# New order tables for five engines, and new PSUM banks, in a two-layer streaming encoder

## The chip, the cores and the metric

The kernel runs on all 8 cores of one Trainium2 chip (cores 0 to 3 are one die, 4 to 7 the other). All cores run the same program, each on its own share of the batch: one prompt of 2048 rows and 4 sample sequences of 16 rows. The metric is the device time in microseconds of the slowest core.

## The reference, cut to what matters

One inference step goes through two layers, with D_MODEL = 1024. Layer 0 mixes banded attention with a gated delta rule. Layer 1 takes trailing means over 2, 4, 8 and 16 positions.

```python
def ab_layer(h, norm_g, w_in, ..., w_out, cache_k, cache_v, s0, conv_hist, pos0):
    z = rms_norm(h, norm_g) @ w_in
    a_q, a_k, a_v, a_g, b_qkv, b_g, b_beta, b_alpha = split_cols(z, AB_WIDTHS)
    ...                                       # per-head RMS norm of q and k
    o_a = o_a.reshape(Bn, T, A_WIDTH) * jax.nn.silu(a_g)      # banded attention with sinks
    c, new_hist = causal_conv(b_qkv, conv_hist, conv_w)       # 4 taps, then SiLU
    ...                                       # l2 norm of bq, bk; beta, g
    o_b, s_new = gated_delta_rule(bq, bk, bv, beta, g, s0.astype(f32), chunk)
    o_b = rms_norm(o_b, o_norm).astype(h.dtype).reshape(Bn, T, B_WIDTH) * jax.nn.silu(b_g)
    y = h + jnp.concatenate([o_a, o_b], axis=-1) @ w_out

def pool_layer(h, norm_g, w_in, w_grp, scale, w_out, hist, pos0):
    z = rms_norm(h, norm_g) @ w_in
    u, gate = z[..., :C_WIDTH], z[..., C_WIDTH:]
    ...                                       # trailing means of u, minus u, by group
    mixed = jnp.einsum('btgc,gcd->btgd', pooled.reshape(Bn, T, POOL_GROUPS, C_GROUP), w_grp.astype(f32))
    mixed = (mixed.reshape(Bn, T, C_WIDTH) * scale.astype(f32)).astype(h.dtype)
    y = h + (mixed * jax.nn.silu(gate)) @ w_out
```

The outputs are both results and the last rows or states of every mixer.

## The kernel before, in words

The rows of a core are cut into 17 tiles: tile 0 holds the 64 sample rows, tiles 1 to 16 hold 128 prompt rows each. Units are tile 0 alone (unit 0) and then pairs of tiles (units 1 to 8). Layer 1 counts its tiles by q; its q = 0 is tile 1, and the sample comes last.

Each of the five engines has a program that is a list of small items, written out by hand-made tables: ORDER_PE (TensorE, 799 items), ORDER_ACT (ScalarE, 741), ORDER_DVE (VectorE, 725), ORDER_POOL (GpSimd, 177) and ORDER_SP (the DMA queue of SyncE, 172). An item is a name with its indices, and in ORDER_PE also the PSUM bank or banks it writes, behind a colon. `home` holds these banks for all engines. An engine issues its items strictly in the order of its table; each item waits by itself, on semaphores, for its operands and for the buffers that it overwrites, and whatever stands behind a waiting item on that engine waits too.

```python
        home = dict(order(ORDER_PE))
...
            for (name, *at), _ in order(ORDER_PE):
                mine[name](*at)
```

The items that matter here:

- Layer 0. NB.t transposes and scales the normalised tile t. PC.u.c.j is a projection for the convolution (L621, or L597 in unit 0); CA.u.c.j its taps (ScalarE L1076, VectorE L1316), CB.u.c.j its SiLU. PQ.t and PK.t project q and k, v (L602). L1.u, LR.u.m, LX.u.m, LC1.u and LC2.u solve the triangular system of a unit by levels m = 2 to 32 (L781, L793, L808, L813); POOL's part of L1.u is L1729. DT.u.j transposes the convolved k and q of a unit, which SP's RI.u.0 to RI.u.2 load back from memory. SA, SB carry the delta rule's state. O.t.n is a half of the output projection of tile t (TensorE L944, VectorE L1553); on SP it stores the half row block to hd (L1933), waits for that store, and loads the residual of the next tile (L1907, t_hx<-xp).
- Weights of layer 1. POOL's WL.0 to WL.3 load the four blocks u0, u1, g0 and g1 (L1773), each behind the last use of the layer-0 weights in its place. WL.4 loads wgrp (m) and the two halves of woc (o0, o1), behind the last gate projection; WL.6 loads the small band matrices.
- Layer 1. SP's E1.0 waits until layer 0's buffers are free and then loads the first three row blocks from hd (L1944, t_EA<-hd); later blocks are loaded one by one, behind the store of a result. ScalarE's E1.q squares a block (L1245), POOL's E1.q finishes the norm, ScalarE's EN.q scales it (L1250), E2.q transposes it (L953), EU.q.n and EG.q.n project (L602, L597), EP.q.n takes the means (L987), EM.q.n is the per-group map (L1009), EO.q.n the output projection (L602).

The lines behind WL.4, E1.0 and O.t.n:

```python
                elif part == 4:
                    e.wait_ge(pe_g, n_g(last, 1))
                    e.dma_start(out=Wab[:, 24576:26624], in_=wgrp).then_inc(ld_w1["m"], 16)
                    for n in range(2):
...
                h_in(0)
                h_in(1)
                h_in(2)
...
                if t + 1 < NTL:
                    e.wait_ge(st_h[n], 16 * (t + 1))
                    res_in(t + 1, n)
```

Of the kernel before, what the change touches and what calls it, by code (L numbers as in the profile page):

```python
# [2099 lines left out]
```

## Time and profile before

| | |
|---|---|
| median of 3 runs | 875.85 us (875.53 to 878.69) |
| profiled execution, span of the slowest core (core 4) | 877.6 us |
| span of the fastest core (core 6) | 846.6 us |
| TensorE busy on core 4 | 708.1 us (81%) |
| VectorE | 585.7 us (67%) |
| ScalarE | 496.9 us (57%) |
| GpSimd | 225.5 us (26%) |
| moved by DMA on core 4 | 87.83 MB |

The span runs from the first to the last instruction of a core; the profiled execution's own time is that of its slowest core, 877.6 us, and lies between the runs. Busy shares are averages over stages: the weights' arrival up to some 40 us, layer 0 up to some 510 us, layer 1 behind it, with the last tiles of layer 0's mixer B running beside layer 1's first.

### The profile page before, as it was taken

To read this page: it belongs to the slowest core of one execution; us is meant where nothing else is said; L and a number is where in the kernel's file an instruction comes from. 1 tells how busy PE (TensorE), PEld (TensorE's weight loads), DVE (VectorE), ACT (ScalarE), POOL (GpSimd) and SP (SyncE) were. 2 spreads that over 40 slices of the span, in tenths; PEclk is the share of its full clock that TensorE was granted. 3 is DMA by queue.
4 is the path that set the end of the run, shared out by engine and by line. 5 is a ranking of instruction groups with operands and counts; after the bars stand their busy time and mean duration, and the time that the engine had idled before them with its cause. 6 is when DMAs were issued, how large, how long until landed. Compare 5 with 4: busy or idle time off the path is not lost.

```text
span 877.6 us, 25690 instructions; the slowest of 8 cores (846.6 to 877.6 us)
## 1 busy us (share of the span) xinstructions
PE 708.1 (81%) x8524; PEld 500.5 (57%) x8611; DVE 585.7 (67%) x1336; ACT 496.9 (57%) x983; POOL 225.5 (26%) x287
## 2 busy tenths in 40 slices
...
GB/s 158 194 172 59 58 36 61 142 161 38 63 79 44 73 50 63 55 38 74 27 73 200 144 168 200 121 117 122 110 133 134 134 80 76 144 74 96 121 65 48
DMA packets 39829, 87.83 MB, mean 100 GB/s; under 512 B 7503, under 2 KB 12879, under 8 KB 37910
## 3 DMA queue, kind: packets, MB, share of 16 engines
...
## 4 chain that ended last, share of the span: by engine, by line
PE 49%; DVE 17%; issue 13%; DMA 11%; ACT 5%; POOL 2%; DVEq 1%; SPq 1%; ACTq 0%; POOLq 0%
PE psb L602 15%; PE psb L597 7%; DVE t_EA L1316 7%; PE psb L621 6%; PE psb L944 4%; DMA hd<-t_hx 4%; DMA t_Wab<-wab 4%; DMA t_EA<-hd 3%; PE psb L793 2%; DVE t_EA L1324 2%; PE psb L1009 1%; PE psb L752 1%; PE psb L808 1%; PE psb L953 1%; PE psb L813 1%
## 5 line engine op out<-in xcount | busy, mean ns | idle before, releaser
L602 PE MATMUL psb<-t_Wab,t_EA 128*128 128x512 bf16 (+3 forms) x775 | 173.6, 371 | 21.1 <-DMA t_Wab<-wab 4.8
L1316 DVE SCALAR_TENSOR_TENSOR t_EA<-psb,t_par,t_EA 128x256 f32<-128x256 f32 x288 | 136.0, 481 | 38.8 <-ACT t_EA L1076 17.7
L597 PE MATMUL psb<-t_EA,t_Wab 128*128 128x128 bf16 (+1 forms) x2272 | 134.0, 217 | 5.2 <-DVE t_gA L1365 1.5
L597 PEld LDWEIGHTS psb<-t_EA,t_Wab 128*128 128x128 bf16 x2272 | 126.1, 98 | 10.0 <-issue 7.5
L602 PEld LDWEIGHTS psb<-t_Wab,t_EA 128*128 128x128 bf16 (+1 forms) x816 | 77.6, 101 | 94.0 <-issue 27.8
L621 PE MATMUL psb<-t_EA,t_Wab 128*128 128x259 bf16 x768 | 116.2, 304 | 11.0 <-DVE t_EA L1316 3.1
L621 PEld LDWEIGHTS psb<-t_EA,t_Wab 128*128 128x128 bf16 x768 | 78.3, 108 | 38.0 <-issue 19.0
L1076 ACT ACTIVATE t_EA<-psb,t_par 128x256 f32<-128x256 f32 x96 | 45.0, 472 | 41.2 <-PE psb L621 41.0
L1657 POOL TENSOR_TENSOR t_r<-t_r,t_half 128x10 f32<-128x10 f32 (+1 forms) x17 | 34.0, 2003 | 131.0 <-DVE t_r L1331 131.0
L1083 ACT ACTIVATE t_EA<-t_EA 128x256 f32<-128x256 f32 (+1 forms) x108 | 42.1, 396 | 28.0 <-DVE t_EA L1316 11.2
L1124 ACT ACTIVATE t_EA<-psb,t_negM 128x512 bf16<-128x512 f32 (+2 forms) x72 | 45.9, 653 | 16.4 <-PE psb L679 16.0
L1743 POOL TENSOR_TENSOR t_Sm<-t_Sm,t_EE 128x512 f32<-128x512 f32 x15 | 15.7, 1046 | 138.9 <-ACT t_Sbf L1212 138.7
L1586 DVE SCALAR_TENSOR_TENSOR t_EA<-psb,t_scale_h,t_EA 128x128 bf16<-128x128 f32 (+1 forms) x136 | 37.3, 338 | 17.3 <-PE psb L1009 17.3
L1591 DVE TENSOR_TENSOR t_EA<-psb,t_EA 128x512 f32<-128x512 f32 (+1 forms) x34 | 23.4, 689 | 35.2 <-PE psb L602 35.2
L1575 DVE SCALAR_TENSOR_TENSOR t_EA<-t_tg,psb 128x512 bf16<-128x512 f32 (+1 forms) x34 | 22.7, 668 | 34.9 <-ACT t_tg L1275 34.8
L1259 ACT ACTIVATE t_EA<-psb 128x512 bf16<-128x512 f32 (+1 forms) x34 | 20.2, 595 | 44.6 <-PE psb L602 37.1
L1553 DVE TENSOR_TENSOR t_hx<-psb,t_hx 128x512 f32<-128x512 f32 (+1 forms) x34 | 23.3, 686 | 31.3 <-PE psb L944 19.0
L1476 DVE TENSOR_TENSOR t_R<-psb,t_cb 128x512 bf16<-128x512 f32 (+1 forms) x43 | 28.5, 663 | 20.6 <-PE psb L793 20.6
L1324 DVE SCALAR_TENSOR_TENSOR t_EA<-t_EA 128x256 bf16<-128x256 f32 x84 | 36.6, 457 | 1.9 <-ACT t_EA L1083 1.5
L1275 ACT ACTIVATE t_tg<-psb 128x512 f32<-128x512 f32 (+1 forms) x34 | 19.7, 583 | 31.9 <-PE psb L597 31.8
L1664 POOL TENSOR_SCALAR t_rst<-t_st 128x1 f32<-128x1 f32 (+1 forms) x17 | 3.8, 223 | 128.8 <-ACT t_EA L1245 128.4
L1300 DVE TENSOR_TENSOR t_EA<-psb,t_par 128x1024 bf16<-128x1024 bf16 (+1 forms) x17 | 20.0, 1188 | 24.5 <-PE psb L590 24.3
...
## 6 DMA issues: line engine op xcount, KB each, us to landing
...
```

Of the source, the lines that this page charges most:

```text
L597: i = e.matmul(bank[b][:, c * NT:(c + 1) * NT], lhsT=W[:, k, c * 128:(c + 1) * 128], rhs=xT[:, k, 0:NT], start=(k == 0), stop=(k == 7))
L602: i = e.matmul(bank[b][0:NT, 0:n], lhsT=xT[:, k, 0:NT], rhs=W[:, k, 0:n], start=(k == 0), stop=(k == 7))
L621: i = e.matmul(bank[b][:, 0:259], lhsT=W0("c%d" % c)[:, k, j * 128:(j + 1) * 128], rhs=XT[u % 2][:, k, :], start=(k == 0), stop=(k == 7))
L944: i = e.matmul(bank[b][0:size(t), :], lhsT=cat, rhs=WO0[n][:, k, :], start=(k == 0), stop=(k == 7))
L1076: e.activation(out=yv[k % 3], in_=bank[bk][:, 3:259], func=AF.Copy, scale=w).then_inc(act_tap)
L1083: e.activation(out=thv[k % 2][:, 0:W], in_=yv[k % 3][:, 0:W], func=AF.Tanh, scale=0.5).then_inc(act_th)
L1124: e.activation(out=Pt[(n - 1) % 5][0:nk, 0:4 * NT], in_=bank[b][0:nk, 0:4 * NT], func=AF.Exp, scale=0.125, bias=negM[0:nk, v:v + 1]).then_ ...
L1316: e.scalar_tensor_tensor(out=yv[k % 3], in0=bank[bk][:, j:j + 256], scalar=w, in1=yv[k % 3], op0=ALU.mult, op1=ALU.add).then_inc(dve_tap)
L1324: e.scalar_tensor_tensor(out=conv_out(u, c)[:, b, 0:W], in0=th, scalar=1.0, in1=y, op0=ALU.add, op1=ALU.mult).then_inc(dve_silu)
L1476: return e.tensor_tensor(out=out[0:n, 0:64 * th].rearrange("p (t c) -> p t c", t=th), in0=bank[b][0:n, 0:64 * th].rearrange("p (t c) -> p ...
L1586: e.scalar_tensor_tensor(out=mgT[:, ch, 0:NT], in0=bank[b][:, c * NT:(c + 1) * NT], scalar=scale_h[:, ch:ch + 1], in1=gT1[q % 2][:, ch, 0: ...
L1657: e.tensor_tensor(out=r, in0=r, in1=half[0:NT, 0:10], op=ALU.pow).then_inc(pool_r10)
```

## The change

All five tables are written anew, with the same items in each: no item is added or left out, and no line of the programs changes. In ORDER_PE the bank behind the colon changes for most items. An item moves by four places on average in the tables of TensorE, VectorE and ScalarE, and by two to three on POOL and SP. Among the moves: on POOL, WL.4 goes from ahead of E1.0 to behind L1.5, WL.3 from behind WL.2 to ahead of WL.1, and the KD items (kdec and kG) go behind the DK and L1 items of their unit; on TensorE, PC.1.0.0 and PC.1.0.1 go ahead of PQ.0, EG.0.0, EG.0.1 and EM.0.0 go ahead of the second half of EU.0; on VectorE, NB.2 goes ahead of CB.0.0.2, and SA.4.1 to ON.4.1 go behind L1.5 and E2.0. The lines around these (the whole diff replaces nearly every line of the tables):

```diff
 ORDER_PE = """
-NB.0:0 PC.0.0.0:1 NB.1:2 NB.2:3 PQ.0:4 PC.1.0.0:5 PC.1.0.1:6 PC.1.0.2:7 PK.0:0 PQ.1:1 PK.1:2 PQ.2:3 PC.1.0.3:5 MX:6 AT.0:7
...
-L1.5:5 E2.0:2 LR.5.2:4 E2.1:1 EU.0.0:3 LX.5.2:07 EU.0.1:6 LR.5.4:5 EU.1.0:2 LX.5.4:14 EU.1.1:0 LR.5.8:7 O.5.0:3 LX.5.8:65
-EG.0.0:2 LR.5.16:1 O.5.1:4 LX.5.16:07 EP.0.0:3 EP.0.1:6 LR.5.32:5 OC.4.0:1 EG.0.1:2 LX.5.32:40 E2.2:7 EM.0.0:3 LC1.5:5 EM.0.1:6
-O.6.0:1 LC2.5:4 EP.1.0:2 EP.1.1:0 DW.5.0:7 DW.5.1:5 EO.0.0:3 DT.6.0:6 EO.0.1:4 EU.2.0:2 DT.6.1:1 SA.5.0:07 EU.2.1:5 O.6.1:3
...
+NB.0:0 PC.0.0.0:1 NB.1:2 NB.2:3 PC.1.0.0:4 PC.1.0.1:5 PQ.0:6 PC.1.0.2:7 PK.0:0 PQ.1:1 PK.1:2 PQ.2:3 PC.1.0.3:4 MX:5 PC.0.1.0:7
...
+AC.16:2 SA.4.1:72 DG.5.1:1 O.4.0:7 O.4.1:1 SB.4.1:64 DV.5:0 O.5.0:3 OC.3.1:5 L1.5:7 E2.0:0 LR.5.2:7 EU.0.0:0 EG.0.0:2 EG.0.1:5
+EP.0.0:6 LX.5.2:40 E2.1:7 EM.0.0:1 LR.5.4:6 EU.0.1:4 LX.5.4:07 EU.1.0:6 EP.0.1:2 LR.5.8:4 EU.1.1:0 LX.5.8:73 EM.0.1:5 LR.5.16:2
+OC.4.0:4 E2.2:6 EP.1.0:7 LX.5.16:30 EP.1.1:2 LR.5.32:1 O.5.1:3 LX.5.32:05 O.6.0:1 LC1.5:0 EO.0.0:5 LC2.5:0 DT.6.0:3 EO.0.1:7
...
 ORDER_DVE = """
-NB.0 NB.1 CA.0.0.0 CA.0.0.1 CA.0.0.2 CB.0.0.0 CB.0.0.1 CA.0.0.3 CB.0.0.2 CB.0.0.3 NB.2 CA.1.0.0 CA.1.0.1 CA.1.0.2 CB.1.0.0
...
-OC.3.1 ON.4.1 L1.5 E2.0 E2.1 LR.5.2 LR.5.4 LR.5.8 O.5.0 LR.5.16 EG.0.0 O.5.1 LR.5.32 OC.4.0 EG.0.1 E2.2 EM.0.0 EM.0.1 O.6.0
...
+NB.0 CA.0.0.0 CA.0.0.1 CA.0.0.2 CB.0.0.0 CB.0.0.1 CA.0.0.3 NB.1 NB.2 CB.0.0.2 CA.1.0.0 CB.0.0.3 CA.1.0.1 CB.1.0.0 CA.1.0.2
...
+G.16.1 AC.16 DG.5.0 DG.5.1 DK.5.0 DK.5.1 ON.4.0 OC.3.0 O.4.0 DV.5 L1.5 E2.0 SA.4.1 OC.3.1 SB.4.1 ON.4.1 LR.5.2 O.4.1 E2.1 LR.5.4
+EG.0.0 O.5.0 EG.0.1 LR.5.8 LR.5.16 EM.0.0 EM.0.1 LR.5.32 O.5.1 EO.0.0 E2.2 OC.4.0 EO.0.1 DT.6.0 O.6.0 DT.6.1 DY1.6 EG.1.0 SA.5.0
...
 ORDER_POOL = """
...
-PK.12 DK.4.0 NA.15 HA.8 DK.4.1 L1.4 NA.16 PK.13 PK.14 SA.3.1 ON.3.0 PK.15 WL.0 WL.1 PK.16 WL.2 WL.3 SA.4.0 ON.3.1 DY2.5 SA.4.1
-DY3.5 KD.5.0 DG.5.0 KD.5.1 WL.4 DK.5.0 WL.6 E1.0 DK.5.1 E1.1 L1.5 ON.4.0 E1.2 SA.5.0 ON.4.1 SA.5.1 DY2.6 E1.3 DY3.6 KD.6.0 DG.6.0
...
+HA.8 DK.4.0 ON.2.1 DK.4.1 L1.4 PK.13 NA.16 PK.14 PK.15 WL.0 SA.3.1 WL.3 PK.16 ON.3.0 WL.1 KD.4.1 SA.4.0 WL.2 ON.3.1 DY2.5 SA.4.1
+DY3.5 DG.5.0 KD.5.0 DK.5.0 KD.5.1 WL.6 E1.0 DK.5.1 E1.1 L1.5 WL.4 E1.2 ON.4.0 ON.4.1 SA.5.0 DY2.6 E1.3 DG.6.0 DY3.6 DK.6.0 DK.6.1
...
 ORDER_SP = """
...
-CB.8.1.3 CI.4 AC.13 O.2.0 O.2.1 CB.8.2.3 AC.14 GI.5 GI.6 UH.8 AC.15 CI.5 O.3.0 AC.16 O.3.1 E1.0 GI.7 O.4.0 O.4.1 RI.6.1 RI.6.0
...
+CB.8.0.3 O.2.0 AC.13 O.2.1 CI.4 CB.8.1.3 AC.14 O.3.0 O.3.1 CI.5 CB.8.2.3 AC.15 AC.16 RI.6.1 E1.0 RI.6.0 O.4.0 CI.6 O.4.1 RI.6.2
```

## Rows read from the trace of the kernel before

**Rows 1.** The profile page, its first line.
```profile
span 877.6 us, 25690 instructions; the slowest of 8 cores (846.6 to 877.6 us)
```

**Rows 2.** Spans of the cores: span, mean granted TensorE clock.
```profile
core 0: 871.6 us, clock 0.938
...
core 4: 877.6 us, clock 0.935
...
core 6: 846.6 us, clock 0.960
```

**Rows 3.** Windows, 500 to 550 us, core 4, then core 6: busy, clock, DMA.
```profile
500.00:550.00 50.00, 20.05 (x216) 13.06 (x217) 21.27 (x40) 17.53 (x34) 20.81 (x27) 0.73 0.76 178
...
500.00:550.00 50.00, 41.90 (x560) 26.94 (x561) 24.22 (x41) 27.58 (x50) 13.68 (x21) 0.93 0.76 180
```

**Rows 4.** The chain of waits, core 4: start, us, what.
```profile
484.77 17.26 DMA hd<-t_hx
```

**Rows 5.** Timeline of core 4, passage: start, us, engine, line, idle before.
```profile
514.40 1.06 POOL L1778 DMA_DIRECT2D t_Wab<-woc  x2
...
518.24 1.58 SPq L1944 DMA_DIRECT2D t_EA<-hd  x3
...
537.88 1.06 ACT L1245 ACTIVATE t_EA<-t_EA 128x1024 bf16<-128x1024 f32 x1 [18.64 <-DMA t_EA<-hd]
...
541.07 0.64 PE L781 MATMUL psb<-t_cb,t_Bf 64*64 64x64 bf16 x16 [22.69 <-POOL t_Bf L1719]
```

**Rows 6.** Timeline of core 6, the same passage.
```profile
501.23 1.27 SPq L1944 DMA_DIRECT2D t_EA<-hd  x3
...
502.79 1.07 POOL L1778 DMA_DIRECT2D t_Wab<-woc  x2
503.07 0.83 SPq L1933 DMA_DIRECT2D hd<-t_hx  x1
...
506.04 1.06 ACT L1245 ACTIVATE t_EA<-t_EA 128x1024 bf16<-128x1024 f32 x1 [1.28 <-DMA t_EA<-hd]
...
511.01 2.43 POOL L1729 TENSOR_TENSOR t_Xt<-t_Bf,t_cb 64x512 bf16<-64x512 bf16 x2
...
511.75 1.01 PE L953 MATMUL psb<-t_cb,t_EA 128*128 128x128 bf16 x8 [1.88 <-ACT t_EA L1250]
...
526.35 0.33 SPq L1907 DMA_DIRECT2D t_hx<-xp  x1
```

**Rows 7.** Timeline of core 0: POOL's woc, then SP's loads.
```profile
510.80 1.07 POOL L1778 DMA_DIRECT2D t_Wab<-woc  x2
...
511.28 2.54 SPq L1944 DMA_DIRECT2D t_EA<-hd  x3
```

**Rows 8.** Landings on core 4 of wgrp (L1776), then woc (L1778).
```profile
DMA to landing us min/median/max: 8.1/8.1/8.1
...
DMA to landing us min/median/max: 14.7/18.6/22.5
```

**Rows 9.** Groups by line, TensorE, core 4, 560 to 800 us.
```profile
L602 PE MATMUL psb<-t_Wab,t_EA 128*128 128x512 bf16 x347 | 81.1, 379 | 4.5 <-DVE t_EA L1560 1.4 <-DVE t_EA L1586 1.2 <-issue 1.1
L597 PE MATMUL psb<-t_EA,t_Wab 128*128 128x128 bf16 x752 | 45.6, 219 | 0.0
...
L987 PE MATMUL psb<-t_EA 128*128 128x128 bf16 x96 | 12.4, 218 | 0.0
...
L793 PE MATMUL psb<-t_X,t_Bf 64*64 64x64 bf16 x272 | 7.5, 195 | 0.0
```

**Rows 10.** Timeline of core 4, the start.
```profile
33.59 1.23 DVE L1300 TENSOR_TENSOR t_EA<-psb,t_par 128x1024 bf16<-128x1024 bf16 x1 [4.31 <-PE psb L590]
...
38.28 3.59 PE L602 MATMUL psb<-t_Wab,t_EA 128*64 128x512 bf16 x8 [4.80 <-DMA t_Wab<-wab]
...
44.15 0.48 DVE L1316 SCALAR_TENSOR_TENSOR t_EA<-psb,t_par,t_EA 128x256 f32<-128x256 f32 x1 [9.34 <-ACT t_EA L1076]
```

**Rows 11.** Windows of core 4, 150 to 480 us.
```profile
150.00:480.00 330.00, 275.65 (x3436) 203.55 (x3467) 278.02 (x631) 222.18 (x455) 100.02 (x104) 0.92 0.27 76
```

More of the change, by code:

```diff
@@ new lines @@
+AS.0.0.0:0 AS.0.0.1:6 AS.0.0.2:4 PQ.3:5 AS.0.0.3:1 AS.0.0.4:0 PC.1.2.1:6 PK.3:2 DY2.0:4 AV.0.0:1 AS.0.1.0:0 AS.0.1.1:0 DG.0.0:4
+AS.0.1.2:7 AS.0.1.3:0 AS.0.1.4:7 DK.0.0:60 NB.4:4 AT.1:7 PC.1.2.2:1 PC.1.2.3:4 AS.1.0.0:7 AS.1.1.0:6 L1.0:0 AT.2:1 AV.0.1:4
+PC.2.0.0:5 LR.0.2:1 AS.2.0.0:2 LX.0.2:07 PC.2.0.1:1 PC.2.0.2:3 PQ.4:4 AV.1.0:6 AV.1.1:5 LR.0.4:0 PC.2.0.3:7 PK.4:2 LX.0.4:10
+LR.0.8:1 AS.2.0.1:0 PC.2.1.0:3 LX.0.8:31 DT.1.0:6 PC.2.1.1:1 DW.0.0:7 DT.1.1:5 DV.0:6 PC.2.1.2:0 G.2.0:3 PC.2.1.3:5 PC.2.2.0:1
@@ new lines @@
+DW.5.0:5 DW.5.1:0 EG.1.0:2 SA.5.0:64 DT.6.1:7 OC.4.1:5 EG.1.1:3 EU.2.0:1 O.6.1:7 EM.1.0:0 SB.5.0:62 O.7.0:4 DY2.6:6 EM.1.1:2
+SA.5.1:10 DG.6.0:5 EU.2.1:3 DG.6.1:1 DK.6.0:67 E2.3:2 EO.1.0:5 EO.1.1:1 DK.6.1:67 EU.3.0:3 SB.5.1:25 L1.6:1 EG.2.0:6 LR.6.2:7
+EP.2.0:3 EP.2.1:1 EU.3.1:4 O.7.1:0 LX.6.2:32 EG.2.1:1 LR.6.4:5 DV.6:7 E2.4:6 EG.3.0:0 LX.6.4:32 EM.2.0:5 EM.2.1:4 OC.5.0:7
+EU.4.0:6 LR.6.8:3 O.8.0:2 LX.6.8:51 EO.2.0:4 LR.6.16:3 EO.2.1:7 EP.3.0:5 EP.3.1:1 LX.6.16:34 O.8.1:0 LR.6.32:7 EU.4.1:5 LX.6.32:63
@@ new lines @@
+OC.6.0:1 EO.5.0:2 EO.5.1:7 O.11.0:1 LX.7.8:02 E2.7:5 O.11.1:7 LR.7.16:0 EU.7.0:2 LX.7.16:50 EG.7.0:4 OC.6.1:6 LR.7.32:2 EU.7.1:1
+LX.7.32:50 EM.6.1:3 E2.8:7 LC1.7:6 O.12.0:2 LC2.7:5 DT.8.0:0 EU.8.0:6 DT.8.1:7 DW.7.0:3 DW.7.1:5 EG.7.1:2 EO.6.0:0 EO.6.1:7
+EP.7.0:4 EG.8.0:2 O.12.1:0 EM.7.0:7 EP.7.1:3 SA.7.0:54 EP.8.0:1 EM.7.1:6 DY2.8:3 EG.8.1:7 EU.8.1:1 EO.7.0:6 EO.7.1:3 SB.7.0:20
+E2.9:6 DG.8.0:1 EP.8.1:5 SA.7.1:43 EM.8.0:2 EM.8.1:0 DG.8.1:5 EU.9.0:6 DK.8.0:41 DK.8.1:27 EO.8.0:0 EU.9.1:5 EO.8.1:4 DV.8:1
@@ L110 @@
+EG.16.0:5 EM.15.1:3 EP.16.0:6 EP.16.1:0 EG.16.1:2 EM.16.0:7 EO.15.0:1 EO.15.1:6 EM.16.1:3 EO.16.0:4 EO.16.1:0
 """
 ORDER_ACT = """
[L112 to L114 removed]
@@ new lines @@
+DW.1.1 CA.3.2.0 DT.2.1 SA.1.0 CB.3.1.2 CB.3.1.3 CB.3.2.0 DY1.2 CA.3.2.1 CA.3.2.2 AT.5 AS.4.1.1 SB.1.0 NA.9 AS.5.0.0 CA.3.2.3
+AS.5.0.1 SA.1.1 G.3.1 G.4.1 NB.9 CB.3.2.1 CB.3.2.2 DG.2.0 DG.2.1 AS.5.1.0 AS.5.1.1 ON.1.0 DY3.2 AT.6 G.5.0 CB.3.2.3 CA.4.0.0
+AS.6.0.0 AS.6.0.1 CA.4.0.1 CA.4.0.2 NA.10 CB.4.0.0 PQ.7 PK.7 ON.1.1 LX.2.2 CB.4.0.1 CB.4.0.2 SB.1.1 AS.6.1.0 NB.10 CA.4.0.3
+CA.4.1.0 CA.4.1.1 LX.2.4 OB.1.0 CB.4.0.3 CB.4.1.0 OB.1.1 CB.4.1.1 CA.4.1.2 LX.2.8 CA.4.1.3 G.6.0 CB.4.1.2 PQ.8 CA.4.2.0 CB.4.1.3
@@ new lines @@
+CA.1.1.0 CB.0.1.3 CA.1.1.1 CA.1.1.2 CB.1.1.0 MZ DT.0.0 PN.2 DY1.0 CA.1.1.3 NB.3 CB.1.1.1 CB.1.1.2 G.0.0 MW CA.0.2.0 CB.1.1.3
+CA.0.2.1 CA.0.2.2 G.0.1 CB.0.2.0 MV DY2.0 CA.0.2.3 CB.0.2.1 CB.0.2.2 DY3.0 CA.1.2.0 CA.1.2.1 DG.0.0 AV.0.0 PK.3 NB.4 CB.0.2.3
+DK.0.0 CB.1.2.0 CB.1.2.1 CA.1.2.2 CA.1.2.3 PN.3 L1.0 LR.0.2 CB.1.2.2 CB.1.2.3 G.1.0 AV.0.1 CA.2.0.0 CA.2.0.1 LR.0.4 CA.2.0.2
+CB.2.0.0 LR.0.8 AV.1.0 CA.2.0.3 AV.1.1 CB.2.0.1 CB.2.0.2 DT.1.0 CA.2.1.0 CB.2.0.3 DT.1.1 DY1.1 CA.2.1.1 DV.0 PK.4 CB.2.1.0 DY2.1
```

287 lines of the change are left out of this document (131 added, 156 removed).

## The prediction

> **What bounds the kernel now.** The time is that of the slowest core, so the first view to read is the one of the cores. One program ends at 846.6 us on core 6 and at 877.6 us on core 4 [rows 1, 2]. Thirty-one microseconds between cores that run the same instructions are more than I would look for in any reordering of the layers, so I looked for the place where they part. The windows show it: from 500 to 550 us core 4's TensorE is busy 20.05 us and core 6's 41.90 us, at about the same DMA traffic (178 and 180 GB/s) [rows 3]. That stretch is the passage from layer 0 to layer 1.
>
> Two streams meet there. POOL's item WL.4 issues the layer-1 weights wgrp (the m weights) and woc (o0, o1); SP's item E1.0 issues the first three row loads of layer 1 (t_EA<-hd, the hb buffers). Neither waits for the other, and the order in which they come is a race. On core 4 SP issues its loads at 518.24, 3.84 us after woc at 514.40; the first load is used only at 537.88, TensorE stands 22.69 us for the matmul L781 behind it [rows 5]. On core 6 SP comes 1.56 us before woc (501.23 against 502.79), and the first load is used at 506.04, 4.81 us after its issue. The next thing on that core's SP, a store issued at 503.07, 0.28 us after woc, holds SP until 526.35, that is 23.28 us [rows 6]. So what comes after woc waits for woc, and what comes ahead of it does not. Core 0 stands between them: loads 0.48 us after woc [rows 7]. From the issue of these loads to the end of the span it is 877.6 - 518.24 = 359.4 us on core 4, 871.6 - 511.28 = 360.3 on core 0, and 846.6 - 501.23 = 345.4 on core 6 [rows 2, 5 to 7]. Losing the race costs about 14 to 15 us, and the slowest core is one that loses it. Core 4 loses because SP had stood 17.26 us for one store while the earlier layer-1 weights streamed [rows 4].
>
> **The change part by part.** No instruction is added or removed, so every term is a wait.
>
> *WL.4 behind the loads.* In POOL's new table WL.4 stands behind E1.0, E1.1 and L1.5. POOL's E1.0 and E1.1 need ScalarE's squares of the first two loaded tiles, so woc cannot be issued before two of the three loads have landed and the third is in the queue. The race is gone on every core. On core 4 this returns 359.4 - 345.4 = 14.0 us. The bounds are 0 (the loads are late for another reason) and 15.
>
> *What is late next.* woc now comes later on all cores. From core 6's rows, POOL's L1.5 work (L1729) ends at 511.01 + 2.43 = 513.44, 12.2 us after the loads' issue [rows 6], so WL.4 goes at +12.2. wgrp lands 8.1 us after its issue and woc's halves after 14.7 and 22.5 us [rows 8]: the m weights at +20.3, o0 at +27, o1 at +35. TensorE starts E2.0 at +10.5 (511.75) [rows 6]. In the new table there stand between E2.0 and EM.0.0, the first user of m, two E2 (1.01 us each [rows 6]), one EU of 8 matmuls at 81.1/347 = 0.234 us, so 1.87 us, two EG of 32 at 45.6/752 = 0.061, so 1.94 each, one EP of 8 at 12.4/96 = 0.129, so 1.03, one LR of 16 at 7.5/272 = 0.028, so 0.44, and an LX of twice that [rows 9]. Together 10.1 us: EM.0.0 is reached at +20.6, just as m lands. Up to EO.0.0, the first user of o0, the list has 4 EU, 2 EG, 4 EP, 3 E2, 5 LR, 5 LX, and 2 O (8 matmuls like EU's): 7.5 + 3.9 + 4.1 + 3.0 + 2.2 + 4.4 + 3.7 = 28.8, so +39, behind o0 and o1 both. The store of O.4.1 will now be the one that meets woc; held 23.28 us it ends near +36, SP then issues the reload RI.6.2, which DT.6.0 needs, and with the 4.81 us of a row load it lands near +41. DT.6.0 stands one EO behind EO.0.0, at +41. The covers are as long as the waits, to a microsecond. I take 1 us, with 0 and 10 as bounds (10: VectorE stands at O.5.0 or O.5.1 for a residual load that the same hold makes late, and the triangular levels LR.5 queue behind it in VectorE's table).
>
> *The passage's earlier weights.* WL.2 and WL.3 were issued together behind PC.8.2.3; now WL.3 goes behind PQ.16, ahead of WL.1, and only WL.2 behind PC.8.2.3. That should shorten the 17.26 us hold [rows 4], and SP's E1.0 should come near POOL's point. In the old run SP came between 1.56 us before it and 3.84 after. I take level with it to 1 us after.
>
> *The start.* TensorE's table puts PC.1.0.0 and PC.1.0.1 ahead of PQ.0, which waits for the fourth weight block until 38.28 and takes 3.59 us. VectorE has their operand ready at 33.59 + 1.23 = 34.82, so they may start 7.05 us before 41.87, and VectorE, which idled 9.34 us until 44.15, gets its first taps of unit 1 that much earlier [rows 10]. The other weight blocks do not come earlier, so I take half, 3.5 us, between 0 and 7.
>
> *The rest of layer 0, and the banks.* VectorE is busy 278.02 of 330 us from 150 to 480 us on core 4 [rows 11]. Of the 52 idle us an order can give back some or cost more; each item's neighbours move by some four places in each table, and the spacing of the levels on VectorE is about as before (four gaps of at most two items in units 1 to 4, against three). I take 0, with 8 us to each side, about a sixth of the idle. Layer 1 keeps the same TensorE work behind E2.0.
>
> *Sum, on core 4's span.* Old woc issue 514.40, less the start's 3.5, is 510.9; SP's loads 1 us later, 511.9; then core 6's 345.4 and the 1 us above: 858.3 us. The profiled execution's 877.6 us lies 1.75 above the median of the three runs (875.85), so in medians the forecast is 858.3 - 1.75 = 856.6, say 857 us.
>
> *A rule that speaks against it.* On core 4 loads issued 3.84 us behind woc waited 19.64 us for their first use, and on core 6 a store 0.28 us behind it waited 23.28 [rows 5, 6]. The Trainium skill, page "DMA: Bandwidth & Descriptors", section "Queues, rings and completion order", says that each DMA engine alternates packet by packet between the queues that have work, so that a small transfer on SP's queue should share with POOL's and not stand behind it. By that rule the place of WL.4 would matter little and the sum would be about 872; by the rows it is 857, and the rows decide for me.
>
> **The rivals.**
> - *The queues share, and core 4 is late for another cause.* Then only the start's 3.5 us is left: 877.6 - 3.5 - 1.75 = 872 us. For it speaks that traffic in the passage is equal on both cores; against it, that the two cores whose loads follow woc lose 14 to 15 us, and the one whose loads go ahead does not. 0.08.
> - *The hole moves.* The covers above are too short and every core waits 10 to 15 us at EM.0.0 or DT.6.0: 867 to 872 us, say 869. For it: they fit to a microsecond only. 0.11.
> - *All goes well.* The start gives 7 us, layer 0 another 5, and nothing waits for woc: 846 us. 0.14.
> - *Slower: two holds in series.* If WL.2's block (g0) still streams when SP issues the loads, they wait 19.64 and not 4.81 us, 14.8 more, and as WL.4 now waits for them, the woc hold follows behind instead of running beside it: all of wgrp and woc is still to come when TensorE has its first tile. Before, one hold was paid, now two. With 10 us or more of the second one uncovered it is 857 + 24.8 = 882 us. It ends slower than before once the second hold stands out over its cover by more than 4 us beyond the first's 14.8. For it: the 17.26 us hold is of just these blocks; against: only one block, not two, is issued late now. 0.17, with what layer 0's new order may lose counted here.
> - The forecast, 857 us, has 0.50 and a range of its own of 849 to 868.
>
> **How the numbers follow.** I call no change what lies within 0.5% of 875.85, 871.5 to 880.2 us, about what such a measurement can tell apart. Faster: 0.50 + 0.14, 0.045 of the moved hole, 0.025 of the sharing rival, 0.02 of the last: 0.73. Same: 0.055 + 0.065 + 0.02, so 0.14. Slower: 0.13 of the last. The range of 844 to 876 takes in the good case and the first two rivals and leaves out the slow one, and a little below.
>
> **What would show it.** Right: on every core SP's three loads come before wgrp and woc, the first is used 4 to 6 us after its issue, L781's wait of 22.69 us is down to a few, cores 0 and 4 come close to core 6, and TensorE from 500 to 550 us is busy some 40 us on all. PC.1.0.0 starts before 38 us. Wrong: a wait of TensorE on a weight block at EM.0.0 or EO.0.0, or on a reload at DT.6.0, of over 10 us; or the loads still landing 15 us or more after their issue; or the loads issued on the slowest core later than 518 us, which would say that layer 0 lost.

## The result, and the profile after

| | before | after |
|---|---|---|
| median of 4 runs each | 875.69 us | 830.01 us (829.62 to 831.68) |
| ratio, 95% interval | | 0.948 (0.9453 to 0.9508) |
| span of the slowest core, profiled | 877.6 us (core 4) | 828.8 us (core 2) |
| span of the fastest core | 846.6 us | 821.8 us |

The forecast was 857 us, in a range of 844 to 876. The kernel after is 27 us below the forecast and 14 below the range. In the runs below, executions in which one die was disturbed are left out of medians and ratios, and e10, whose profiled execution was such a one, has no stages in the table.

Line numbers after are 3 lower than before; in the experiments they are 18 lower than before, as their tables are laid out in longer rows (the unchanged copy of after excepted). The page of after begins, beside [rows 1]:

```profile
span 828.8 us, 25777 instructions; the slowest of 8 cores (821.8 to 828.8 us)
```

The cores lie within 7 us, where it was 31 [rows 2]: core 4, the slowest before, is now the fastest.

```profile
core 2: 828.8 us, clock 0.968
...
core 4: 821.8 us, clock 0.968
```

To find the place, cut each span at two ends of VectorE: that of the last gate projection of layer 0 (G.16.1, the last L1365), and that of the first tile's output projection in layer 1 (EO.0.1, the second L1591). Before, core 4:

```profile
508.67 0.68 DVE L1365 SCALAR_TENSOR_TENSOR t_EA<-t_tg,psb 128x512 bf16<-128x512 f32 x1
...
578.66 0.68 DVE L1591 TENSOR_TENSOR t_EA<-psb,t_EA 128x512 f32<-128x512 f32 x1
```

After, core 2:

```profile
481.99 0.69 DVE L1362 SCALAR_TENSOR_TENSOR t_EA<-t_tg,psb 128x512 bf16<-128x512 f32 x1
...
530.53 0.69 DVE L1588 TENSOR_TENSOR t_EA<-psb,t_EA 128x512 f32<-128x512 f32 x1 [0.17 <-PE psb L599]
```

From slowest core to slowest core, layer 0 is shorter by 509.3 - 482.7 = 26.6 us, the passage by 70.0 - 48.5 = 21.5, and the rest by 298.2 - 297.6 = 0.6. In the mean over the eight cores these are 501.5 to 480.2, 60.1 to 47.8 and 299.1 to 297.2. So there are two gains of about one size. The second was forecast; the first is what the forecast left out.

**Layer 0.** The window of [rows 11] after, core 4 again, and the one of [rows 3]:

```profile
150.00:480.00 330.00, 287.99 (x3768) 214.15 (x3769) 290.57 (x678) 236.35 (x495) 102.97 (x108) 0.97 0.36 97
500.00:550.00 50.00, 46.98 (x563) 30.60 (x562) 28.50 (x61) 26.62 (x48) 9.46 (x12) 0.97 0.47 130
```

VectorE gets 678 instructions done in these 330 us where it was 631. Its whole of layer 0 reads best from the start. Before, cores 4 and 6 (columns: TensorE, weight loads, VectorE, ScalarE, POOL, granted clock, DMA):

```profile
0.00:500.00 500.00, 381.47 (x4507) 279.46 (x4549) 378.10 (x914) 315.00 (x652) 142.01 (x179) 0.91 0.37 89
...
0.00:500.00 500.00, 386.42 (x4637) 281.04 (x4637) 387.27 (x937) 321.22 (x666) 149.05 (x187) 0.94 0.39 95
```

After, core 4:

```profile
0.00:480.00 480.00, 380.98 (x4644) 281.54 (x4645) 382.34 (x934) 315.15 (x667) 148.84 (x186) 0.95 0.41 100
```

VectorE is busy 382.34 us in 480, before 378.10 in 500: about as much work with 24 us less idle time. That sets the slowest core of before beside the fastest of after; against core 6, the fastest before, it is 15 us less. Some of the waits that went are in the view of waits, 150 to 480 us, core 4 (total us, times, longest). VectorE, then ScalarE, before:

```profile
DVE t_DT L1461 <- PE psb L752: 5.9, 5, 1.7
DVE t_EA L1316 <- ACT t_EA L1076: 5.2, 10, 0.9
...
ACT t_EA L1076 <- PE psb L621: 29.7, 41, 2.1
```

The same three after:

```profile
DVE t_DT L1458 <- PE psb L749: 2.7, 1, 2.7
...
DVE t_EA L1313 <- ACT t_EA L1073: 0.6, 1, 0.6
...
ACT t_EA L1073 <- PE psb L618: 9.7, 16, 1.3
```

L621 is the projection PC, L1076 and L1316 its taps on ScalarE and VectorE; L1461 is VectorE's step on the decay matrix (t_DT), which waits for a matmul (L752). Before, ScalarE took a projection 0.2 to 0.4 us after its end, in the mean of each of the units 2 to 8 (cores 4 and 6); after, TensorE is 0.6 to 3.5 us ahead (cores 2 and 6). ScalarE's row is not a gain by itself: its waits elsewhere rose, and all of them in this window fall only from 100.5 to 94.1 us in the mean over the cores. VectorE's fall from 26.0 to 18.3. Up to the last gate projection, VectorE's waits sum to 85.4 us before and 66.8 after in the mean over the cores.

**The passage**, core 2 after, beside [rows 5, 6]:

```profile
486.39 1.27 SPq L1941 DMA_DIRECT2D t_EA<-hd  x3
...
491.75 1.06 ACT L1242 ACTIVATE t_EA<-t_EA 128x1024 bf16<-128x1024 f32 x1 [4.23 <-DMA t_EA<-hd]
...
494.95 0.44 PE L778 MATMUL psb<-t_cb,t_Bf 64*64 64x64 bf16 x16 [1.99 <-POOL t_Bf L1716]
...
499.39 1.07 POOL L1775 DMA_DIRECT2D t_Wab<-woc  x2
...
516.68 0.33 SPq L1904 DMA_DIRECT2D t_hx<-xp  x1
```

The three loads come 13 us ahead of woc and the first is used 5.36 us after its issue. TensorE stands 1.99 us at the L1 matmul, where it was 22.69. The hold now falls on a later store: SP waits 13.0 us, until 516.68, for the store that it issued at 503.28, behind woc; nobody on TensorE waits for it.

**The start**, core 4 after, beside [rows 10]:

```profile
31.85 2.53 DVE L1297 TENSOR_TENSOR t_EA<-psb,t_par 128x1024 bf16<-128x1024 bf16 x2 [4.03 <-PE psb L587]
...
34.63 3.62 PE L618 MATMUL psb<-t_EA,t_Wab 128*128 128x259 bf16 x16 [1.59 <-DVE t_EA L1297]
38.19 2.42 PE L599 MATMUL psb<-t_Wab,t_EA 128*64 128x512 bf16 x8
...
37.20 1.07 DVE L1313 SCALAR_TENSOR_TENSOR t_EA<-psb,t_par,t_EA 128x256 f32<-128x256 f32 x2 [2.69 <-ACT t_EA L1073]
```

The two projections start at 34.63 and end when the q weights land; VectorE has its first taps of unit 1 at 37.20 instead of 44.15.

### The profile page after: what moved, and what is told of

Read it like the earlier page. It is cut to its first block, busy times and chain, and to the rows that moved or that the text cites. A ratio compares the mean times of both kernels' runs of the same rounds, so it can differ in the third digit from the quotient of the medians.

```text
span 828.8 us, 25777 instructions; the slowest of 8 cores (821.8 to 828.8 us)
## 1 busy us (share of the span) xinstructions
PE 704.2 (85%) x8611; PEld 498.0 (60%) x8611; DVE 581.3 (70%) x1336; ACT 487.7 (59%) x983; POOL 225.7 (27%) x287
## 4 chain that ended last, share of the span: by engine, by line
PE 54%; DVE 15%; issue 11%; DMA 11%; ACT 5%; POOL 3%; DVEq 1%; SPq 1%; ACTq 0%; POOLq 0%
PE psb L599 16%; PE psb L594 10%; PE psb L941 5%; PE psb L618 5%; DVE t_EA L1313 5%; DMA t_cf<-cf 4%; PE psb L1006 2%; DMA t_EA<-hd 2%; PE psb L790 1%; DMA sav<-t_EA 1%; PE psb L805 1%; DMA t_hx<-xp 1%; DVE t_EA L1321 1%; DMA hd<-t_hx 1%; PE psb L950 1%
## 5 line engine op out<-in xcount | busy, mean ns | idle before, releaser
L599 PE MATMUL psb<-t_Wab,t_EA 128*128 128x512 bf16 (+3 forms) x816 | 177.4, 365 | 6.0 <-DVE t_EA L1583 1.8
L594 PE MATMUL psb<-t_EA,t_Wab 128*128 128x128 bf16 (+1 forms) x2272 | 141.2, 223 | 9.8 <-DMA t_Wab<-wab 3.2
L594 PEld LDWEIGHTS psb<-t_EA,t_Wab 128*128 128x128 bf16 x2272 | 132.7, 101 | 17.4 <-issue 14.4
L618 PE MATMUL psb<-t_EA,t_Wab 128*128 128x259 bf16 x768 | 106.6, 288 | 8.6 <-DVE t_EA L1297 4.1
L618 PEld LDWEIGHTS psb<-t_EA,t_Wab 128*128 128x128 bf16 x768 | 74.5, 102 | 29.7 <-issue 13.0
L1121 ACT ACTIVATE t_EA<-psb,t_negM 128x512 bf16<-128x512 f32 (+2 forms) x72 | 46.0, 654 | 26.6 <-PE psb L676 24.4
L1164 ACT ACTIVATE t_X<-psb 128x512 bf16<-128x512 f32 (+2 forms) x42 | 24.5, 583 | 32.8 <-PE psb L805 32.7
L587 PE MATMUL psb<-t_cb,t_EA 128*128 128x128 bf16 (+1 forms) x136 | 11.8, 241 | 33.3 <-ACT t_EA L1052 32.1
L1686 POOL TENSOR_TENSOR t_rg<-t_cf,t_gg 128x512 f32<-128x512 f32 x16 | 16.9, 1057 | 80.9 <-DVE t_e L1419 72.5
L941 PE MATMUL psb<-t_Woab,t_catA 128*128 128x512 bf16 (+1 forms) x136 | 35.0, 379 | 2.4 <-DVE t_catB L1543 1.2
L941 PE MATMUL psb<-t_Woab,t_catB 128*128 128x512 bf16 (+1 forms) x136 | 34.9, 379 | 0.0
```

Source lines behind the costliest of these rows:

```text
L594: i = e.matmul(bank[b][:, c * NT:(c + 1) * NT], lhsT=W[:, k, c * 128:(c + 1) * 128], rhs=xT[:, k, 0:NT], start=(k == 0), stop=(k == 7))
L599: i = e.matmul(bank[b][0:NT, 0:n], lhsT=xT[:, k, 0:NT], rhs=W[:, k, 0:n], start=(k == 0), stop=(k == 7))
L618: i = e.matmul(bank[b][:, 0:259], lhsT=W0("c%d" % c)[:, k, j * 128:(j + 1) * 128], rhs=XT[u % 2][:, k, :], start=(k == 0), stop=(k == 7))
L941: i = e.matmul(bank[b][0:size(t), :], lhsT=cat, rhs=WO0[n][:, k, :], start=(k == 0), stop=(k == 7))
L1121: e.activation(out=Pt[(n - 1) % 5][0:nk, 0:4 * NT], in_=bank[b][0:nk, 0:4 * NT], func=AF.Exp, scale=0.125, bias=negM[0:nk, v:v + 1]).then_ ...
```

## The experiments

Stages in the mean over the eight cores of the profiled execution: end of the last gate projection (G), passage from there to EO.0.1 with the least and the largest of a core, and the rest. Each ratio is to the kernel before in the same set of runs; medians of sets differ by some 3 us.

| run | median us | ratio to before (95%) | G | passage | rest |
|---|---|---|---|---|---|
| before | 875.69 | 1 | 501.5 | 60.1 (51.2 to 71.7) | 299.1 |
| after | 830.01 | 0.948 (0.9453 to 0.9508) | 480.2 | 47.8 (47.1 to 48.9) | 297.2 |
| e1_wl4_behind | 865.2 | 0.9845 (0.9816 to 0.9874) | 502.1 | 56.3 (52.8 to 60.5) | 298.2 |
| e2_wl4_ahead | 847.6 | 0.9655 (0.9622 to 0.9688) | 481.0 | 61.4 (60.4 to 63.7) | 297.9 |
| e3_new_layer0 | 849.3 | 0.9668 (0.9612 to 0.9724) | 486.8 | 53.4 (52.3 to 55.6) | 298.4 |
| e4_old_layer0 | 859.2 | 0.9774 (0.9734 to 0.9815) | 503.2 | 48.7 (46.7 to 51.6) | 297.0 |
| e5_new_start | 872.9 | 0.9952 (0.9927 to 0.9978) | 497.0 | 63.2 (50.3 to 71.2) | 298.4 |
| e6_new_to_220 | 866.9 | 0.9868 (0.9834 to 0.9903) | 493.6 | 63.6 (50.5 to 71.4) | 298.1 |
| e8_pc_earlier | 992.4 | 1.1324 (1.1285 to 1.1363) | 630.5 | 56.5 (52.2 to 66.4) | 298.6 |
| e9_pc_later | 893.0 | 1.0174 (1.0144 to 1.0204) | 539.4 | 47.9 (45.1 to 50.1) | 298.0 |
| e10_old_order_free_banks | 882.0 | 1.0057 (1.0028 to 1.0086) | | | |
| e11_new_order_free_banks | 873.2 | 0.9947 (0.9918 to 0.9975) | 512.5 | 49.1 (47.6 to 52.2) | 304.0 |
| e12_pc_earlier_free_banks | 920.3 | 1.0486 (1.0407 to 1.0566) | 550.8 | 57.4 (51.7 to 65.4) | 300.5 |
| e13_gates_later | 873.8 | 0.9958 (0.9934 to 0.9981) | 521.9 | 47.7 (46.0 to 49.9) | 298.4 |
| e14_new_order_fit_banks | 835.5 | 0.9527 (0.9502 to 0.9552) | 486.1 | 48.8 (45.6 to 51.2) | 297.4 |
| e15_old_order_fit_banks | 877.0 | 0.9987 (0.9968 to 1.0005) | 503.5 | 62.5 (52.1 to 70.9) | 298.5 |
| e16_after_again | 832.6 | 0.948 (0.9459 to 0.9501) | 480.2 | 48.8 (46.5 to 51.6) | 297.5 |
| e17_bands_first | 834.3 | 0.9522 (0.9486 to 0.9558) | 479.2 | 50.1 (47.0 to 53.0) | 298.1 |

### Where the gain lies: WL.4 alone, and the two halves of the tables

```diff
 ORDER_POOL, e1, from before
-DG.5.0 KD.5.1 WL.4 DK.5.0 WL.6 E1.0 DK.5.1 E1.1 L1.5 ON.4.0 E1.2
+DG.5.0 KD.5.1 DK.5.0 WL.6 E1.0 DK.5.1 E1.1 L1.5 WL.4 ON.4.0 E1.2
 ORDER_POOL, e2, from after
-KD.5.0 DK.5.0 KD.5.1 WL.6 E1.0 DK.5.1 E1.1 L1.5 WL.4 E1.2
+KD.5.0 DK.5.0 KD.5.1 WL.4 WL.6 E1.0 DK.5.1 E1.1 L1.5 E1.2
```

> The kernel before with one item moved: POOL's WL.4 (wgrp and the halves of woc) from ahead of DK.5.0 to behind L1.5, as in the new table; all else as before. If the race of these weights with layer 1's first row blocks made the long passage, the loads come ahead of woc on every core, the first square follows 5 to 6 us behind their issue, the passage from the last gate projection (VectorE's G.16.1) to the first output projection (EO.0.1) falls from 70 us on core 4 to the 52 us of core 6, G.16.1 stays at 496 to 509 us, and the time is 857 to 861. If the race was only a sign of a late SP queue, the passage stays over 60 us and the time is 870 to 876.

The time fell by 1.55%, 13.6 us of 878.2 (13.0 by the medians): the race of the weights with the loads, by itself. The passage of the worst core is 60.5 us instead of 71.7, G the same. It is not the 52 us of the best old core on all of them, and the time lies between the two expected ranges. Core 3:

```profile
519.12 1.26 SPq L1926 DMA_DIRECT2D t_EA<-hd  x3
...
523.70 1.06 ACT L1227 ACTIVATE t_EA<-t_EA 128x1024 bf16<-128x1024 f32 x1 [3.04 <-DMA t_EA<-hd]
...
526.88 0.64 PE L763 MATMUL psb<-t_cb,t_Bf 64*64 64x64 bf16 x16 [7.08 <-POOL t_Bf L1701]
...
531.35 1.08 POOL L1760 DMA_DIRECT2D t_Wab<-woc  x2
```

The first load is used 4.58 us after its issue, and yet TensorE stands 7.08 us, as SP issues the loads only 8.5 us after this core's last gate projection (510.6), behind a store issued at 513.88 whose end SP awaits until 518.18. In the kernel after they follow by 3.7 us (486.39 against 482.7). That, and what the new orders put into the hole, is the rest of the passage's gain.

> Head of the new tables, tail of the old: what the kernel after had begun by 450 us on core 4 (439 of TensorE's items and their fellows) stands in the new order and with the new banks, everything behind it in the old order, WL.4 ahead of E1.0 included. The prediction gave the start 3.5 us and the rest of layer 0 nothing: by it 872 to 876. The stages of the two profiles say that layer 0 gave some 21 us and that it adds to the passage: G.16.1 at 480 to 488 us, passage as before (52 to 72), time 848 to 856.

> The converse: what the kernel before had begun by 495 us on core 4 in the old order with the old banks, everything behind it in the new order and banks, WL.4 behind L1.5 included. By the prediction nearly the whole gain is here (857 to 860 for WL.4 alone, and 830 if there is nothing in layer 0). By the stages the passage gives some 20 us and the rest of layer 1 none: G.16.1 at 496 to 509 us, passage 48 to 50, time 852 to 858.

The cuts: e3 takes the new order as far as AS.15.1.0 on TensorE, AS.15.1.0 on ScalarE, CA.8.2.1 on VectorE, KD.4.1 on POOL and O.2.0 on SP; e4 takes the old order as far as AS.16.0.1, AS.16.0.1, DT.5.0, ON.3.1 and O.2.1. The rest of each list follows in the order of the other kernel. Both halves gain: 3.3% (29 us) for the new layer 0, 2.3% (20 us) for the new passage, together a little over the 5.2% of the whole. The 29 us rest on two executions only, 845.8 and 852.8 us; e4 lies 1 us above its range. In e3 the loads also won the race, some 2 us ahead of woc on the four cores read (core 2: loads at 493.41, woc at 495.58), without WL.4 being moved, so a part of its 29 us is the passage's.

> The kernel after with one item moved back: POOL's WL.4 ahead of WL.6 and E1.0. If the race is what the new place of WL.4 removes, the loads from hd stand some 4 us behind woc and land 15 to 20 us after their issue, the passage grows from 48 us to 62 to 70 and the time to 843 to 850. If the new orders around it had already made the race harmless (the loads are issued 3.7 us after G.16.1, where it was 8.9), the time is 830 to 835.

The time is in the range of the race, and the cause is another one. Core 2:

```profile
486.46 3.16 SPq L1926 DMA_DIRECT2D t_EA<-hd  x3
...
490.45 1.07 POOL L1760 DMA_DIRECT2D t_Wab<-woc  x2
...
491.02 1.06 ACT L1227 ACTIVATE t_EA<-t_EA 128x1024 bf16<-128x1024 f32 x1 [3.53 <-DMA t_EA<-hd]
...
519.55 0.26 PE L966 MATMUL psb<-t_EA 128*128 128x128 bf16 x1 [12.73 <-DMA t_EA<-bnd]
```

The loads are ahead of woc and not late, as WL.4 stands behind the KD items and comes late by itself. TensorE waits 12.73 us at EP.0.0 for the band matrices (WL.6), which now follow wgrp and woc on POOL's queue. Issue to landing of the first of them, in e2, then in the kernel after (core 2 both):

```profile
DMA to landing us min/median/max: 25.5/25.5/25.5
```

```profile
DMA to landing us min/median/max: 7.2/7.2/7.2
```

The Trainium skill, page "DMA: Bandwidth & Descriptors", section "Two DMAs through the same engine are not ordered", says that within one queue of one DMA engine descriptors start in order; these landings agree.

> The kernel after with WL.4 moved to between WL.6 and E1.0: still ahead of E1.0, but behind the band matrices. In the run with WL.4 ahead of both, the loads from hd came 4 us ahead of woc and were not late; TensorE stood 12.7 us at EP.0.0 for the band matrices, which landed 25.5 us after their issue (7.2 in the kernel after). If this queue place behind WL.6 is all that the new place of WL.4 is worth under the new orders, the bands land within 10 us, the passage is 47 to 51 us and the time 828 to 834. If the loads or the stores suffer too from weights issued 9 us earlier, 838 to 848.

```diff
 ORDER_POOL, e17, from after
-KD.5.0 DK.5.0 KD.5.1 WL.6 E1.0 DK.5.1 E1.1 L1.5 WL.4 E1.2
+KD.5.0 DK.5.0 KD.5.1 WL.6 WL.4 E1.0 DK.5.1 E1.1 L1.5 E1.2
```

834.3 us, passage 50.1 and no wait at EP.0.0; the first band matrix lands after 8.2 us on core 2. So with the new orders around it, WL.4 may stand ahead of E1.0, but not ahead of WL.6. It is not faster than the kernel after (0.9522 against 0.948, with intervals that overlap).

### Layer 0 in pieces

> The head of the new tables up to what the kernel after had begun by 70 us on core 4 (23 of TensorE's items, to DT.0.0), everything behind it as before. The prediction's step on the start: PC.1.0.0 and PC.1.0.1 ahead of PQ.0 bring 3.5 us (0 to 7) and they last to the end, so the last gate projection comes 3.5 us earlier in the mean over the cores (501.5 us before) and the time is 871 to 874. Rival: the start's gain is taken back by waits before L1.1, and the time is 875 to 879.

> The head of the new tables up to what the kernel after had begun by 220 us on core 4 (178 of TensorE's items), everything behind it as before. In the mean over the cores the kernel after is 5.5 us earlier at L1.0, 12.0 at L1.2, 17.6 at L1.4 and 21.3 at the last gate projection. If each stretch of layer 0 gains by its own order, 10 to 12 us are there by L1.2 and no more is won behind it: last gate projection at 490 us in the mean, time 863 to 868. If an early lead alone (a start with fewer waits) set the rest going, it goes on to 480 us and the time to 855.

The cuts on TensorE are behind DT.0.0 and AS.5.1.1. The start is 5.5 us at L1.0 (VectorE's, which ends at 105.4 in the mean before and at 99.9 here), 4.5 at G, 0.48% of the time: as forecast. With the new order to 220 us the gain is 8.2 us at L1.2 (10 to 12 were expected) and 7.9 at G: each piece keeps most of what it gains, and nothing runs on by itself behind a cut. In the kernel after the gain in the mean is 8.1 us at L1.0 (97.3; the expectation's 5.5 is the start's share), 12.0 at L1.2, 17.6 at L1.4, 21.3 at G: spread over the whole layer.

### Is it the lead of the projections?

```diff
 ORDER_PE, e8, from before (one of 84 places; the banks as before)
-AC.4:1 LX.2.2:03 OC.1.0:1 LR.2.4:0 PC.4.0.3:3 AV.6.0:7 PC.4.1.0:4 LX.2.4:05 PC.4.1.1:2
+AC.4:1 LX.2.2:03 PC.4.0.3:3 OC.1.0:1 PC.4.1.0:4 LR.2.4:0 PC.4.1.1:2 AV.6.0:7 LX.2.4:05
 ORDER_PE, e9, from after (one of 72)
-PQ.9:2 PK.9:4 PC.5.1.0:7 PC.5.1.1:6 AS.7.0.1:5 O.0.0:0 PQ.10:5 AS.7.1.0:3
+PQ.9:2 PK.9:4 AS.7.0.1:5 O.0.0:0 PQ.10:5 PC.5.1.0:7 PC.5.1.1:6 AS.7.1.0:3
```

> The kernel before with the 84 projections PC of units 2 to 8 moved up by two places in TensorE's table (three in units 7 and 8) past items of other banks, 166 exchanges of neighbours; banks and the other four tables as before. Theory of the lead: before, ScalarE takes a projection within 0.3 us of its end in every unit, so each late projection goes through to VectorE's taps; two places are 1 to 2 us of lead, VectorE's wait for the taps (17.0 us in layer 0, 8.9 in the kernel after) falls by some 5 us, the last gate projection comes 4 to 8 us earlier, time 868 to 873. Rival: what stands behind the moved projections comes late in their place, and the time is 875 to 880.

> The kernel after with 72 of its projections PC moved back by one place (units 2, 4, 6), two (7, 8) or three (5) in TensorE's table, 115 exchanges of neighbours; banks and the other four tables as after. Theory of the lead: the new order has TensorE 0.5 to 3.3 us ahead of ScalarE's taps; without a part of that lead VectorE's wait for them grows from 8.9 us by 3 to 6, the last gate projection comes 3 to 6 us later, time 833 to 837. Rival: the lead is slack that nothing needs, 829 to 832.

Neither number was near. Two or three places up cost 115 us, one to three places back about 60 (893.0 against 830 to 833). e8, core 4, 150 to 630 us, TensorE and VectorE:

```profile
PE psb L603 <- DVE t_EA L1298: 30.7, 10, 6.0
...
DVE t_EA L1298 <- ACT t_EA L1058: 38.7, 16, 5.6
```

TensorE stands at a projection (L603) until VectorE has read out the bank that it is to write (its taps, L1298), everything behind it in the list is late, and VectorE itself then waits for taps. In the mean over the cores, ScalarE's waits for projections did fall, from 38.5 to 13.9 us, so the lead was there; it was paid for by its waits for AS, the attention scores (15.1 to 50.3), and for PQ (19.9 to 47.7). e9, core 4, 150 to 546 us, ScalarE and VectorE:

```profile
ACT t_EA L1058 <- PE psb L603: 65.3, 31, 6.0
...
DVE t_EA L1298 <- ACT t_EA L1058: 34.2, 18, 4.9
```

Here the chain is hit directly.

```diff
 ORDER_PE, e13, from after (one of 32)
-AC.8:4 PK.11:1 G.9.0:5 PC.6.1.1:7 PC.6.1.2:6 AT.10:2 G.10.0:0 G.9.1:2
+AC.8:4 PK.11:1 PC.6.1.1:7 PC.6.1.2:6 AT.10:2 G.9.0:5 AS.10.0.0:7 AS.10.0.1:4 PC.6.1.3:3 G.10.0:0 G.9.1:2
```

> The kernel after with all 32 gate projections G of tiles 1 to 16 moved back by three places in TensorE's table (95 exchanges of neighbours, nearly as many as the 115 that cost 61 us on the projections PC). If the price lies in the chain from PC over ScalarE's and VectorE's taps, gates cost little: 829 to 835. If any exchange in these tables costs alike, 860 to 890.

The gates cost 41 us (873.8 against 832.6), nearly the whole gain. So the projections' chain is not a special place, and "TensorE has a lead at PC" describes the new order but does not explain it: shifts of either kind, by a few places in one table, cost nearly as much as the redrawing of all five gained, or more. In e8, e9 and e13 each moved item keeps its bank, and TensorE waits longer for VectorE's taps to free one: up to the last gate projection 39.2 us in the mean in e8 (11.1 before), 25.0 in e9 and 17.1 in e13 (10.3 after). So a part of these prices is the bank and not the place; for e8 the next runs take the two apart, for e9 and e13 none does.

### The banks

```diff
 ORDER_PE, e11's and e10's rule: each item takes the bank whose reader is done first (e10, from before)
-DT.3.1:5 PC.5.0.3:3 PC.5.1.0:0 AS.7.1.0:4 PK.9:2 PQ.10:5
+DT.3.1:1 PC.5.0.3:0 PC.5.1.0:2 AS.7.1.0:5 PK.9:3 PQ.10:1
 ORDER_PE, e14, the same rule from exact times (from after)
-G.8.0:3 DT.3.1:7 PQ.9:2 PK.9:4 PC.5.1.0:7 PC.5.1.1:6
+G.8.0:2 DT.3.1:0 PQ.9:7 PK.9:1 PC.5.1.0:0 PC.5.1.1:4
```

> The kernel before with its five orders unchanged and only the banks drawn anew, by a plain rule: each item of TensorE's table takes the bank whose reader is done first (by the times of core 4); 705 of 799 items change their bank. If the choice of banks has a part of its own in the gain, TensorE's waits for readers of a bank in layer 0 (some 15 to 20 us of its 110) shrink by a half and the last gate projection comes 3 to 8 us earlier: 867 to 873. If banks count only together with the order, 874 to 879, as before.

> The kernel after with its five orders unchanged and only the banks drawn by the same plain rule (722 items change). If the new banks are a part of the gain, the plain ones lose 5 to 15 us: 835 to 845. If the new orders alone carry it, 829 to 833.

> The kernel before with the 84 projections moved up two or three places, as in the run that took 994 us, and now all banks drawn anew for this order by the plain rule. In that run TensorE waited 32 us for readers of the banks of these projections (3 before). If the bank that a moved projection meets is the price, most of the 117 us go: 870 to 890, and under 876 if the lead itself is worth anything. If the order is the price (what stands behind a moved projection is late for its own reader), 950 to 994.

The coarse banks cost the old order 0.57%, 5 us (outside the expected 874 to 879), and the new order 41 us (873.2 against 832.6), more than expected. Under e8's order they gave 74 of its 115 us back and left 41 (920.3 against 878.9, between the two expected ranges): so more than half of e8's price was the banks, and the rest the order and what the coarse rule itself costs.

> The kernel after with its five orders unchanged and the banks drawn by the same plain rule, but from exact times: each item takes the bank that has been free longest, by the readings of each of an item's banks by itself in the trace of core 4 of the kernel after (705 items change). The plain banks of the earlier run took an item's two banks as busy until the later of their readers was done. If any banks that fit the times of the order do as well, 828 to 833. If the new tables' own choice is better than what fits their times, 840 to 874.

> The kernel before with its five orders unchanged and banks by the same exact rule from its own trace (652 items change). If its banks were already no hindrance, 872 to 879, and layer 0's share of the gain cannot come from banks without a new order. If they were, the last gate projection comes over 5 us earlier (501.5 in the mean before) and the time is under 870.

> The kernel after, unchanged, beside the two runs above on the same chip: 829 to 832, to compare the first of them with.

Banks fitted exactly to the old order's times change nothing (0.9987, with 1 in the interval): the old banks did not hold the old order back. Banks fitted to the new order's times come to 835.5 us, 2.9 above the unchanged kernel after in the same set and between the two expected ranges. TensorE's wait for the taps to free a bank tells the two choices apart: 23.4 us in the mean up to the last gate projection in e11, 12.2 in e14, 10.3 in the kernel after. The stretch of [rows 11], core 4, in e11 and then in e14:

```profile
150.00:480.00 330.00, 264.33 (x3396) 198.07 (x3430) 267.12 (x613) 210.53 (x443) 93.47 (x98) 0.95 0.30 78
```

```profile
150.00:480.00 330.00, 287.24 (x3749) 215.40 (x3749) 287.60 (x671) 233.44 (x491) 98.33 (x104) 0.96 0.34 92
```

All these choices use all eight banks. The Trainium skill, page "Perfetto Trace Analysis", section "Matmul Optimizations", asks for that. No run here used fewer, and 41 us lie between two choices that both fulfil it under the same five orders. What counted here is that the bank of an item is free when its turn comes; the one other choice that was fitted to the order's times did nearly as well.

Not tried: one engine's table exchanged by itself, or the old banks item by item under the new order.

## Why the prediction was wrong, by its steps

- **What bounds the kernel now: right in place, half of the whole.** The passage was where the cores parted, and it gave 21.5 us on the slowest core. But the prediction looked for the gain almost only where the cores differ from each other, and all eight had as much again to win in layer 0. Its sum had SP's loads at 511.9 us and the end 346.4 us later; on the slowest core after they come at 486.39, and the end 342.4 us later. So 25.5 of the missing 29.5 us lie ahead of the loads, nearly all of them in layer 0.
- **WL.4 behind the loads, -14.0: right.** WL.4 alone is worth 13.6 us; from the loads' issue to the end of the span it is 344.6 to 352.3 us on the cores of e1, where core 4 before took 359.4. Its test came true too: on the eight cores of after the loads lead woc by 12.6 to 13.4 us.
- **What is late next, +1: right.** No wait of more than 1.3 us at EM.0.0, EO.0.0 or DT.6.0 on any core; the hold moved to a store (13.0 us on core 2) and was hidden.
- **The passage's earlier weights: too small.** The hold went as forecast: where SP stood 17.26 us for one store [rows 4], its longest wait for a store ahead of the loads is 3.8 us (core 2 after). But the prediction took SP's loads level with POOL's old point or 1 us behind. They come 3.7 us behind the last gate projection instead of 8.9 on core 4, with the hole filled by other work. This is the passage's second part: 56.3 us in the mean with WL.4 alone, 47.8 to 48.7 with the new orders. And one part of WL.4's move was not priced: it lets the band matrices go first, which under the new order is worth 12.73 us at EP.0.0.
- **The start, -3.5: right.** In e5 5.5 us at L1.0, 4.5 at G, about 4 us in the time.
- **The rest of layer 0, and the banks, 0 with 8 to each side: this step failed.** Layer 0 gained 21.3 us in the mean, so 16 to 17 behind the start, twice the bound, and 26.6 from slowest core to slowest. The prediction had the right row: 52 idle us of VectorE in 330 [rows 11]. It then took a sixth of them as the bound, on the ground that items move by only four places and that the spacing of the triangular levels is about as before. The runs show both grounds to be void: shifts of one to three places in one table cost 41 to 115 us, and VectorE's waits in this window fell at the decay matrix (5.4 to 0.5 us in the mean over the cores) and at the taps (4.2 to 2.5), and little at the levels (2.3 to 1.6). Here the mean displacement said nothing about what the order was worth.
- **The banks within that step** were no gain by themselves (0.9987 and 1.0057 under the old orders) but a condition of it: coarse ones under the new orders gave all but 5 us back.
- **The rest of layer 1: right**, 299.1 to 297.2 us.
- **The rule that spoke against the change** (the Trainium skill, page "DMA: Bandwidth & Descriptors", section "Queues, rings and completion order"; 872 us by it) did not decide the time here: WL.4's place alone was worth 13.6 us. The nearest rival was the one in which all goes well, 846 us; its 5 us for layer 0 were too few by three times.

Open is how much of layer 0's gain is fewer waits and how much the clock that came with them. "Every term is a wait" is not the whole of it: TensorE's busy time up to the last gate projection fell too, from 388.1 to 379.7 us in the mean, for the same work. The time that TensorE was granted the lower of its two levels (1.2 of 2.4 GHz) up to the last gate projection is 75.1 us in the mean before and 52.1 after. Over the eight cores of before, which run one order, G goes up by 0.46 us for each such us (core 6: 61.4 us, G 496.1; core 4: 85.3 us, G 509.3). At that rate 23 us less would go with some 11 of the 21 us; the same fit over the cores of after gives 0.17, some 4 us, so the rate is not firm. In e11 the time at the lower level is 68.3 us, less than before, and G comes 11 us later than before all the same, so waits count by themselves; but no run holds one of the two fixed while the other changes. Nor did a run single out which moves in the layer count.

No run beat the kernel after.
